# Decode state updates of a hybrid HGRN2 / Mamba-2 layer: per-head operations replaced by four-head broadcast tensor operations

## The edit

Per group of four tiles the four ScalarE multiplications become one GpSimd multiplication of 512 columns by a broadcast factor. The fused multiply-add per tile on VectorE becomes a multiplication of the PSUM bank by a broadcast factor into the scratch tile `junkf`, and an addition of `junkf` to the state, 512 columns each. For Mamba-2 the fused product and sum with C becomes a multiplication into `junkf` and a reduction of it along the last axis. The matmuls, loads and stores stay as they are.

```diff
--- before.py
+++ after.py
@@ -1114,19 +1114,26 @@
                     load(b + 1)
                 Sb, hb = Sb_s[b % 2], hb_s[b % 2]
                 for h4 in range(4):
+                    hs4 = slice(h4 * 4, h4 * 4 + 4)
+                    hp = list(range(h4 * 4, h4 * 4 + 4))
                     pm = MMR.next()
                     for j in range(4):
                         h = h4 * 4 + j
                         MM(pm[:, j * 128:(j + 1) * 128], vTb_s[:, h, b:b + 1].to_broadcast([128, 128]), identb[:],
                            [vTb_s, identb], [pm])
+                    TTo("pool", Sb[:, hs4, :], Sb[:, hs4, :], fT_s[:, hs4, b:b + 1].to_broadcast([128, 4, 128]), ALU.mult,
+                        [(Sb, hp), fT_s], [(Sb, hp)])
+                    TTo("dve", junkf[:].rearrange("p (h c) -> p h c", h=4), pm[:].rearrange("p (h c) -> p h c", h=4),
+                        kkT_s[:, hs4, b:b + 1].to_broadcast([128, 4, 128]), ALU.mult, [pm, kkT_s], [junkf])
+                    TTo("dve", Sb[:, hs4, :], Sb[:, hs4, :], junkf[:].rearrange("p (h c) -> p h c", h=4), ALU.add,
+                        [(Sb, hp), junkf], [(Sb, hp)])
                     for j in range(4):
                         h = h4 * 4 + j
-                        ACT(Sb[:, h, :], Sb[:, h, :], AF.Identity, [(Sb, h), fT_s], [(Sb, h)], scale=fT_s[:, h, b:b + 1])
-                        STT("dve", Sb[:, h, :], pm[:, j * 128:(j + 1) * 128], kkT_s[:, h, b:b + 1], Sb[:, h, :], ALU.mult, ALU.add,
-                            [pm, kkT_s, (Sb, h)], [(Sb, h)])
                         MM(STAT[:, h * NS + b:h * NS + b + 1], Sb[:, h, :], qsT_s[:, h, b:b + 1], [(Sb, h), qsT_s], [STAT])
                 DMA("sp", Sb.name, hgs_d[b].rearrange("h k v -> k h v"), Sb[:], [Sb], ())
                 for g2 in range(4):
+                    js4 = slice(g2 * 4, g2 * 4 + 4)
+                    jp = list(range(g2 * 4, g2 * 4 + 4))
                     pm = MMR.next()
                     for gg in range(2):
                         g = g2 * 2 + gg
@@ -1134,15 +1141,19 @@
                            identb[:], [bcb_s, identb], [pm])
                         MM(pm[:, (gg * 2 + 1) * 128:(gg * 2 + 2) * 128], bcb_s[:, 8 + g, b:b + 1].to_broadcast([128, 128]),
                            identb[:], [bcb_s, identb], [pm])
-                    for gg in range(2):
-                        g = g2 * 2 + gg
-                        for jj in range(2):
-                            j = g * 2 + jj
-                            ACT(hb[:, j, :], hb[:, j, :], AF.Identity, [(hb, j), dE], [(hb, j)], scale=dE[:, j, NS + b:NS + b + 1])
-                            STT("dve", hb[:, j, :], pm[:, (gg * 2) * 128:(gg * 2 + 1) * 128], dtx[:, j, b:b + 1], hb[:, j, :],
-                                ALU.mult, ALU.add, [pm, dtx, (hb, j)], [(hb, j)])
-                            STT("dve", dumf[:, 0:128], hb[:, j, :], 1.0, pm[:, (gg * 2 + 1) * 128:(gg * 2 + 2) * 128],
-                                ALU.mult, ALU.mult, [(hb, j), pm], [(yT_s, j)], accum=yT_s[:, j, b:b + 1])
+                    pmv = pm[:].rearrange("p (g t n) -> p g t n", g=2, t=2)
+                    Bb = pmv[:, :, 0:1, :].to_broadcast([128, 2, 2, 128])
+                    Cb = pmv[:, :, 1:2, :].to_broadcast([128, 2, 2, 128])
+                    h4v = hb[:, js4, :].rearrange("p (g t) n -> p g t n", g=2)
+                    j4v = junkf[:].rearrange("p (g t n) -> p g t n", g=2, t=2)
+                    TTo("pool", hb[:, js4, :], hb[:, js4, :], dE[:, js4, NS + b:NS + b + 1].to_broadcast([128, 4, 128]), ALU.mult,
+                        [(hb, jp), dE], [(hb, jp)])
+                    TTo("dve", j4v, Bb, dtx[:, js4, b:b + 1].rearrange("p (g t) o -> p g t o", g=2).to_broadcast([128, 2, 2, 128]),
+                        ALU.mult, [pm, dtx], [junkf])
+                    TTo("dve", h4v, h4v, j4v, ALU.add, [(hb, jp), junkf], [(hb, jp)])
+                    TTo("dve", j4v, h4v, Cb, ALU.mult, [(hb, jp), pm], [junkf])
+                    S.op("dve", lambda e, js4=js4, b=b: e.tensor_reduce(yT_s[:, js4, b], junkf[:].rearrange("p (j n) -> p j n", j=4),
+                                                                      AX.X, ALU.add), [junkf], [(yT_s, jp)])
                 DMA("sp", hb.name, sss_d[b].rearrange("(j two) p n -> (two p) j n", two=2), hb[:], [hb], ())
             CP("act", oS[:], STAT[:, 0:16 * NS], [STAT], [oS])
             TTo("dve", tmpS[:], oS[:], oS[:], ALU.mult, [oS], [tmpS])
```

## The computation

```python
# HGRN2, 16 heads of a 128 x 128 state per sample:
S_new = f[:, None] * S + outer(k, v)          # f, k over the 128 rows, v over the 128 columns
o     = S_new.T @ q
# Mamba-2, 32 heads of a 64 x 128 state per sample, 8 groups (4 heads each) share B and C:
h_new = exp(dt * a) * h + dt * outer(x, B)
y     = h_new @ C
```

## The kernel as it stood

| | before |
|---|---|
| time, median of 2 runs | 6868.6 us (6830.98 to 6906.23) |
| the profiled execution: time; span of the slowest core | 6791.09 us; 6789.5 us |
| spans of the 8 cores | 6758.8 to 6789.5 us |
| busy over the span: PE, VectorE, ScalarE, GpSimd | 56%, 29%, 29%, 8% |
| the sample loop, loads of the first and the last sample issued | 2539.7 us, 2865.7 us |
| from 2635 to 2815 us: busy PE, VectorE, ScalarE, GpSimd | 89.35, 106.42, 73.83, 0.00 us of 180 |
| in the same stretch: granted TensorE clock, DMA share | 0.50, 0.69 |

### Its profile

The page is one execution under the profiler, slowest core; times in us unless marked ns, Lnnn a source line. Parts: engine busy times, 40 slices in busy tenths (PEclk is TensorE's granted clock), DMA queues, the critical chain, the costliest instruction groups (busy, mean ns, idle before and its releaser), DMA issues.

```text
span 6789.5 us, 85327 instructions; the slowest of 8 cores (6758.8 to 6789.5 us)
## 1 busy us (share of the span) xinstructions
PE 3806.5 (56%) x29252; PEld 2993.6 (44%) x29252; DVE 2002.6 (29%) x6019; ACT 1936.1 (29%) x4489; POOL 515.8 (8%) x753
## 2 busy tenths in 40 slices
PE   1103676773554435457636556685555596555687
PEld 1102454542443324446524444574444485444476
DVE  0002333332233335523023332213333212443220
ACT  0014334342333324411013332113333112333211
POOL 1110111110110100001100000010000010000010
PEclk9999787786766665578867667796777797777788
DMA  9991689896799856635953223472222284222365
GB/s 132 134 134 40 94 112 117 107 119 87 124 144 123 151 93 188 183 118 198 206 124 106 100 99 113 164 258 100 99 94 87 102 289 161 100 87 92 132 222 182
DMA packets 575606, 902.03 MB, mean 133 GB/s; under 512 B 51207, under 2 KB 481415, under 8 KB 497927
## 3 DMA queue, kind: packets, MB, share of 16 engines
q0 software_dynamic: 478416, 776.13, 53.0%
q1 hardware_dynamic: 96766, 120.45, 5.9%
HBM read 1024.13 MB, written 187.62 MB: 178 GB/s over the span
## 4 chain that ended last, share of the span: by engine, by line
PE 35%; DMA 18%; DVE 18%; ACT 16%; issue 12%; DVEq 1%; ACTq 0%; another core or an unknown queue 0%; SPq 0%; POOL 0%; POOLq 0%
PE psb L250 34%; ACT sb_RA L263 6%; DMA sb_w<-w_ada 6%; ACT L263 5%; DVE sb_RA L272 5%; DVE sb_RA L276 4%; DMA sb_w<-wcache 3%; DMA wcache<-w_up 2%; DMA sb_w<-w_down 2%; ACT sb_junk L263 2%; DMA sb_RA<-shg 2%; PE psb L253 2%; DVE sb_junkf L276 1%; ACT sb_RA L282 1%; DVE sb_XM L272 1%
## 5 line engine op out<-in xcount | busy, mean ns | idle before, releaser
L250 PE MATMUL psb<-sb_hT,sb_w 128*128 128x256 bf16 (+2 forms) x7424 | 773.3, 263 | 277.5 <-DMA sb_w<-wcache 81.1
L263 ACT ACT_TABLE_LOAD x500 | 641.5, 1283 | 893.8 <-PE psb L250 439.5
L250 PEld LDWEIGHTS psb<-sb_hT,sb_w 128*128 128x128 bf16 x7424 | 653.9, 100 | 387.5 <-issue 289.1
L293 POOL DMA_DIRECT2D sb_w<-wcache x556 | 298.0, 536 | 5004.9 <-PE psb L250 3415.1
L250 PE MATMUL psb<-sb_w,sb_hT 128*128 128x256 bf16 x5120 | 652.1, 292 | 41.3 <-ACT sb_RA L282 17.4
L250 PEld LDWEIGHTS psb<-sb_w,sb_hT 128*128 128x128 bf16 x5120 | 531.8, 105 | 146.1 <-issue 53.9
L250 PE MATMUL psb<-sb_RA,sb_w 128*128 128x256 bf16 (+1 forms) x4096 | 483.7, 282 | 83.8 <-DMA sb_w<-w_down 78.2
L253 PE MATMUL psb<-sb_identb,sb_RA 128*128 128x128 bf16 x896 | 137.7, 277 | 630.4 <-DVE sb_RA L272 251.7
L250 PEld LDWEIGHTS psb<-sb_RA,sb_w 128*128 128x128 bf16 x4096 | 409.9, 100 | 157.1 <-issue 89.5
L272 DVE TENSOR_TENSOR sb_RA<-sb_RA 128x256 bf16<-128x256 f32 (+4 forms) x648 | 279.0, 447 | 412.4 <-ACT sb_RA L263 383.4
L250 PE MATMUL psb<-sb_RA 128*128 128x128 bf16 (+2 forms) x1088 | 184.2, 279 | 354.3 <-DVE sb_RA L272 256.0
(11 more groups left out here) (184 smaller groups left out, 5109.8 us busy)
## 6 DMA issues: line engine op xcount, KB each, us to landing
sb_w<-wcache POOLq DMA_DIRECT2D x556, 1024.0 KB, 5.8
sb_w<-w_ada POOLq DMA_DIRECT2D x48, 1024.0 KB, 29.8
wcache<-w_in POOLq DMA_DIRECT2D x45, 1024.0 KB, 33.2
wcache<-w_up POOLq DMA_DIRECT2D x32, 1024.0 KB, 48.2
wcache<-sb_w SPq DMA_DIRECT2D x20, 1024.0 KB, 10.1
wcache<-w_out POOLq DMA_DIRECT2D x16, 1024.0 KB, 40.8
wcache<-w_down POOLq DMA_DIRECT2D x16, 1024.0 KB, 29.2
hgs<-sb_RA SPq DMA_DIRECT2D x16, 1024.0 KB, 7.0
```

The costliest lines, as they stand in the source:

```text
L250: S.op("pe", lambda e: e.matmul(out, lhsT, rhs, start=start, stop=stop), R, W)
L263: S.op("act", lambda e: e.activation(out, in_, func, **kw), R, W)
L293: S.op(eng, lambda e: e.dma_start(out=out, in_=in_), R, W, dma=chan)
```

## Timing with the edit

Change in run time: +1.5%.

The changed kernel is slower: its time over that of before is 1.0149, with a 95% interval from 1.0109 to 1.019. The medians of all executions are 7009.99 us (6890.67 to 7095.66, 11 runs) and, before, 6813.08 us (10 runs). The profiled execution took 6886.89 us, against 6791.09 us before.

What follows compares the result with a forecast made beforehand. The prediction took a VectorE-TensorE ring, not loads, to pace each sample of the loop. It summed +4.6 and +1.9 us to +6.5 us a sample, about +104 us for 16, plus roughly 25 us for GpSimd: likeliest 6965 us, range 6895 to 7060.

Steps and rivals of the forecast that it cites:

- within 2%: Whole kernel: time within 2% of before, chance 0.57; slower by over 2% 0.40, faster by over 2% 0.03.
- the four terms: Sample loop: HGRN2 half +4.6 us and Mamba-2 half +1.9 us a sample, ScalarE's scalings hidden, GpSimd contention roughly +25 us.
- The terms without GpSimd: Sample loop: HGRN2 and Mamba-2 halves together +6.5 us a sample, about +104 us for 16 samples.
- a ring between VectorE and TensorE: Sample loop: this ring, not the loads, paces each sample; in the HGRN2 half a turn takes 2.96 us.
- The HGRN2 half: Sample loop: STAT waits 1.49 us instead of about 0.35; turn +1.14 us, four times a sample, +4.6 us.
- The Mamba-2 half: Sample loop: VectorE, busy throughout, goes from 2.69 to about 3.15 us a group, +1.9 us a sample.
- ScalarE's work was hidden: Sample loop: ScalarE idles 12.62 us before the next state arrives, a phase ahead of VectorE; the work removed was hidden.
- GpSimd in VectorE's way: Sample loop: GpSimd's operations may hinder VectorE's additions, which read two operands from the same memory; roughly 25 us added.
- The way to the other side: Sample loop: if loads and 16 scalings (4.78 us) set the pace, GpSimd saves 4 us a sample; about 6800 us.

## Looking back

### Why the prediction was right

The forecast was 6965 us, range 6895 to 7060, with "within 2%" as the likeliest; the kernel became 1.49% slower (1.09% to 1.9%), its median of all executions was 7009.99 us, and the mechanism and three of the four terms were right. The terms without GpSimd come to 6.5 us a sample, 97.5 us for 15 samples; with the scalings left on ScalarE and VectorE's instructions changed, the 15 samples between the first and the last store of the Mamba-2 state took 438.9 us against 341.2 us, 97.7 us more. All times of the loop below are of these 15 samples.

- **What paces the loop.** The prediction said that each sample is paced by a ring between VectorE and TensorE: VectorE finishes a tile, TensorE multiplies it by q, only then spreads the next group's vector, and VectorE waits for that. This holds for the HGRN2 half. With nothing changed but the order of TensorE's program, the spreading ahead of the multiplications by q, a group of four tiles there (a turn) fell from 4.10 to 2.06 us, and the changed kernel's loop from 448.6 to 326.0 us for 15 samples.
- **The HGRN2 half, the main cause.** Predicted: the fused operation per tile let TensorE begin after about 0.35 us; a separate multiplication of four tiles and one addition of four tiles hold it back for 1.49 us, and a turn grows from 2.96 to 4.1 us. The trace shows 4.10 us, and TensorE beginning 1.64 us after VectorE instead of 0.49. With this half alone changed, 15 samples took 417.0 us against 341.2 us before, 75.8 of the 107.4 us that the loop lost. Splitting the addition by tile, with the scalings on ScalarE, brought the turn to 3.70 us: so 0.40 us of the 1.14 us is the one large write. That kernel differs from before in this half only by a multiplication of its own and plain additions in place of the fused operations, so the other 0.74 us is the multiplication that now stands ahead of the first finished tile.
- **The Mamba-2 half.** Predicted: VectorE is busy throughout, and per group of four tiles four dependent operations on 512 columns take 3.15 us where eight fused ones took 2.69 us. Measured: 3.18 us; with this half alone changed the loop took 372.0 us, +30.8 us.
- **ScalarE's work was hidden.** Predicted: to take the scalings off ScalarE gains nothing. With them put back on ScalarE, and VectorE's instructions as changed, the loop took 438.9 us, 9.7 us less than with them on GpSimd.
- **GpSimd in VectorE's way.** The direction was right, and the size was the mis-sized term: 25 us was added for 16 samples, and 9.7 us for 15, about 10 us, was measured as the loop with the scalings on GpSimd less the loop with them on ScalarE. The prediction had no row for a GpSimd multiplication and took a round sum.
- **The absolute time, in part luck.** The terms add up to about 129 us, which put on the 6868.6 us of before is 6998 us and not 6965 us; the prediction doesn't name the time that it starts from. The median lies in the range, but two executions of the changed kernel, the profiled one with 6886.89 us and one with 6890.67 us, lie below it. The ratio of 1.0149 on the profiled 6791.09 us makes 101 us. The loop's own loss, 107.4 / 15 x 16 = 115 us, is larger than that and inside the interval (1.019 would be 129 us). In the two profiled executions the loop after began 15.2 us earlier (2524.5 against 2539.7 us for the first load, each on its slowest core); the change touches nothing ahead of the loop, and within one execution of before the cores differ by more, from 2516.5 to 2543.6 us, so this can be scatter.
- **The way to the other side**, that loads and scalings set the pace and that fewer of them would save 4 us a sample, is ruled out: with the same loads and the scalings on GpSimd the loop reached 326.0 us once the spreading stood ahead of the multiplications by q.

VectorE: DVE Perf Modes in the Trainium skill, section "The TRN2 errata", advises operands of 512 elements or more, because each instruction pays a fixed time. The trace agrees on the saving and shows how small it is here: four additions of 128 columns took 0.90 us and one of 512 took 0.69 us. But the change also takes one fused operation apart into two, so VectorE passes over 1024 columns where it passed over 512: 1.49 us from the start of the multiplication to the end of the addition, against 1.13 us for the four fused operations.

### What to carry to other kernels

Count the instructions of an engine last; first find the ring that paces the loop, and ask when the first result reaches the engine that waits for it. A batch of four that delivers all at its end can cost more than four that deliver one by one, and taking a fused operation apart adds a whole pass. Where an engine's program is in order, look at what stands ahead of the work that another engine waits for: here the order of two groups of matmuls was worth 122.6 us in the changed kernel, more than the 107.4 us that the change cost. No run puts the spreading first in the kernel before, so it isn't shown what the change costs once that wait is gone.

### What the runs showed of the hardware

- A GpSimd multiplication of 128 x 512 f32 by a broadcast factor took 1.13 to 1.15 us on average, VectorE's 0.69 us. GPSIMD Engine Reference in the Trainium skill, section "Instruction dispatch", gives about 2.5 cycles per element for two inputs; with the 1.2 GHz of its section "Specifications" that is an estimate of 1.07 us, and the trace agrees within 8%.
- Of VectorE's instructions in the loop only the addition, with both inputs in SBUF, suffered beside GpSimd: it went from 693 ns on average without GpSimd to 797 ns with it, and one took 1.40 us. The operations with one input in PSUM and the reduction stayed at 687 to 692 ns on average, and at 0.69 us each where GpSimd was at work all the while. SBUF — State Buffer in the Trainium skill, section "Who interferes with whom", states this division and calls the shared ports an exclusive lock; the trace agrees on the division.
- Splitting VectorE's work made this worse: with GpSimd at work, four additions of 128 columns took 3.95 us instead of 0.90 us, one for each GpSimd instruction of 1.05 us. The split, a gain of 25.4 us without GpSimd, became a loss of 11.6 us with it (460.2 against 448.6 us). This was not expected.
